# State rotation of a diagonal state-space branch in two chunks of 128 steps, with one phase table for all states

**Profiler page.** How to read it: one execution, slowest core, us unless ns; L and a number is a source line. 1 busy time by engine, 2 the same in 40 slices (tenths; PEclk the granted TensorE clock), 3 DMA queues, 4 the chain that set the end, 5 groups by cost and what they waited for, 6 DMA issues and landing times.

```text
span 1748.7 us, 24006 instructions
## 1 busy us (share of the span) xinstructions
PE 1659.9 (95%) x9104; PEld 1448.4 (83%) x9104; DVE 1353.8 (77%) x1142; ACT 1059.3 (61%) x960; POOL 259.0 (15%) x315
## 2 busy tenths in 40 slices
PE   6979998999899989699999999999999999999996
PEld 6979887999799988588888888888888888888885
DVE  6997456454479766488898998987988988988986
ACT  6545425344446443376776776776777777767774
POOL 2977500000164850000000000000000000000000
PEclk9999998999899999799999999999999999999998
DMA  7433353565444235689999999999999999999992
GB/s 202 153 97 97 110 168 123 191 192 178 136 146 136 87 103 169 216 323 346 359 363 339 356 360 348 359 364 346 351 360 346 352 369 343 355 355 356 352 373 98
DMA packets 236514, 453.78 MB, mean 259 GB/s; under 512 B 12842, under 2 KB 86858, under 8 KB 236442
## 3 DMA queue, kind: packets, MB, share of 16 engines
q1 hardware_dynamic: 235557, 451.51, 73.5%
q0 software_dynamic: 608, 1.21, 0.3%
q10 hardware_dynamic: 277, 0.08, 0.0%
HBM read 451.72 MB, written 1.05 MB: 259 GB/s over the span
## 4 chain that ended last, share of the span: by engine, by line
PE 72%; DVE 14%; POOL 6%; issue 4%; ACT 3%; DMA 1%; SPq 0%; DVEq 0%; ACTq 0%; POOLq 0%
PE bank L1314 21%; PE bank L1316 21%; PE bank L1315 21%; PE bank L1310 6%; DVE conv_acc L1010 3%; DVE raw_lo L867 2%; PE bank L1589 1%; DVE arena L975 1%; DVE unit_lo L1148 1%; POOL arena L509 1%; POOL arena L510 1%; ACT unit_hi L781 1%; ACT raw_hi L577 1%; DMA arena<-in_w_in 1%; DVE arena L964 1%
## 5 line engine op out<-in xcount | busy, mean ns | idle before, releaser
L1148 DVE TENSOR_TENSOR unit_lo<-arena,unit_hi 128x2048 fp32r<-128x2048 f32 x336 | 764.3, 2289 | 126.7 <-ACT unit_hi L781 126.0
L781 ACT ACTIVATE unit_hi<-arena 128x2048 fp32r<-128x2048 f32 x336 | 643.9, 1919 | 214.0 <-PE bank L1316 214.0
L1314 PE MATMUL bank<-unit_hi,picked_hi 128*128 128x512 f32 x896 | 354.5, 396 | 1.7 <-DVE unit_lo L1148 1.6
L1316 PE MATMUL bank<-unit_hi,picked_lo 128*128 128x512 f32 x896 | 349.6, 390 | 0.0
L1315 PE MATMUL bank<-unit_lo,picked_hi 128*128 128x512 f32 x896 | 348.9, 389 | 0.0
L1314 PE MATMUL bank<-hT_hi,raw_hi 128*128 128x256 f32 x960 | 279.8, 291 | 19.3 <-DVE raw_lo L867 12.2
L1315 PE MATMUL bank<-hT_lo,raw_hi 128*128 128x256 f32 x960 | 276.3, 288 | 0.0
L1316 PE MATMUL bank<-hT_hi,raw_lo 128*128 128x256 f32 x960 | 276.2, 288 | 0.0
L867 DVE TENSOR_TENSOR raw_lo<-arena,raw_hi 128x2048 fp32r<-128x2048 f32 x83 | 198.1, 2391 | 100.2 <-ACT raw_hi L577 99.4
L1314 PEld LDWEIGHTS bank<-hT_hi,raw_hi 128*128 128x128 f32 x960 | 189.3, 197 | 22.6 <-issue 13.6
L1314 PEld LDWEIGHTS bank<-unit_hi,picked_hi 128*128 128x128 f32 x896 | 168.2, 188 | 38.2 <-DVE unit_lo L1148 4.6
(11 more groups left out here) (317 smaller groups left out, 1897.5 us busy)
## 6 DMA issues: line engine op xcount, KB each, us to landing
arena<-in_moe_w_gate SPq DMA_DIRECT2D x112, 1024.0 KB, 6.8
arena<-in_moe_w_up SPq DMA_DIRECT2D x112, 1024.0 KB, 7.2
arena<-in_moe_w_down SPq DMA_DIRECT2D x112, 1024.0 KB, 6.7
arena<-in_w_in SPq DMA_DIRECT2D x42, 1024.0 KB, 5.2
arena<-in_ffn_w_gate SPq DMA_DIRECT2D x11, 1024.0 KB, 5.3
arena<-in_ffn_w_up SPq DMA_DIRECT2D x11, 1024.0 KB, 5.3
arena<-in_ffn_w_down SPq DMA_DIRECT2D x11, 1024.0 KB, 5.0
arena<-in_w_o SPq DMA_DIRECT2D x8, 1024.0 KB, 5.0
```

Source lines behind the costliest of these rows:

```text
L781: act.activation(unit_hi[:, q], unit_raw[:, r], ACT.Copy).then_inc(g["split_hi"], 1)
L1148: dve.tensor_tensor(unit_lo[:, q], unit_raw[:, r], unit_hi[:, q].bitcast(F32), ALU.subtract).then_inc(g["split_lo"], 1)
L1314: pe.matmul(o, lhs_hi, rhs_hi, start=first, stop=False)
L1316: return pe.matmul(o, lhs_lo, rhs_hi, start=False, stop=last)
```

**Starting point.**

- time, median of 3 (lowest to highest): 1750.74 us (1749.82 to 1750.83)
- the profiled execution's time, and its span: 1750.76 us, 1748.7 us
- busy: PE, PEld, DVE, ACT, POOL: 1659.9, 1448.4, 1353.8, 1059.3, 259.0 us
- POOL and DVE busy in 577 to 610 us: 29.32, 22.71 us
- one `f_right` operation on VectorE in the first layer, 56.74 us: 0.42 us
- mean granted TensorE clock, whole span: 0.975 of full

**Task.**

```python
def s5_ssm(u, ...):                        # branch B
    lam, dt = lax.complex(a_re, a_im), jnp.exp(log_dt)[:, None]
    a_bar = jnp.exp(lam * dt)
    b_bar = ((a_bar - 1.0) / lam)[..., None] * b
    bu = jnp.einsum('blgh,gph->blgp', uf, b_bar)
    xs[t] = a_bar * xs[t - 1] + bu[t]       # an associative_scan over 256 steps
    y = jnp.real(jnp.einsum('blgp,ghp->blgh', xs, c)) + d_skip * uf
    ...                                     # gelu, GLU

def fox_attention(q, k, v, logf):          # branch A, 8 heads
    F = jnp.cumsum(logf)
    s = q @ k.T * scale + F[query] - F[key]
    ...                                     # causal softmax, times v
```

**Patch.** The phase table has 128 steps for all 8 tiles and is built once for each layer, with one doubling fewer. The steps 128 to 255 use the same phases. The scan runs in two chunks of 128 steps; between them the last state of the first chunk is multiplied by the 128th power of the rotation (four operations of 128x4 elements on VectorE) and is the start value of the second. `f_right` is made by ScalarE.

```diff
-        phase = ...[2 * HJ * T] "p (c j t)" t=T
+        phase = ...[2 * NJ * HT] "p (c j t)" t=HT          # HT = T // 2
+        def chunks(a):
+            return a.rearrange("p j (c t) -> p j c t", t=HT)
+        def phases(pair):
+            return [phase[:, c, 2 * pair:2 * pair + 2].rearrange("p j (o t) -> p j o t", o=1).to_broadcast([P, 2, 2, HT])
+                    for c in range(2)]
 # GpSimd
                 spread_matrices(0)
+                if l:
+                    pool.wait_ge(S_["dve_bu"], l * PER["dve_bu"])
+                ... memset of step 0; doublings while w < HT, over NJ tiles
+                spread_matrices(1)
                 for half in range(2):
-                    if l and half == 0:
-                        pool.wait_ge(S_["dve_bu"], l * PER["dve_bu"])
-                    if half:
-                        pool.wait_ge(S_["dve_bu"], l * PER["dve_bu"] + 2)
-                        pool.wait_ge(S_["pool_back"], l * PER["pool_back"] + 2)
-                    ... memset of step 0; doublings while w < T, over HJ tiles
-                    if half == 0:
-                        spread_matrices(1)
                     for q in range(2):
-                        c_, s_ = (phase[:, c, 2 * q:2 * q + 2] for c in range(2))
+                        c_, s_ = phases(pair)              # y_re, y_im, ta, tb as chunks()
 # ScalarE
+            def forget_right(l, grp):
+                act.wait_ge(S_["dve_f"], l + 1)
+                if grp:
+                    act.wait_ge(S_["pe_s"], l * PER["pe_s"] + 4)
+                for h in range(4):
+                    hd = 4 * grp + h
+                    act.activation(f_right[0:64, h], f_sum[:], ACT.Identity, scale=f_scale[:, hd:hd + 1],
+                                   bias=f_shift[:, hd:hd + 1]).then_inc(S_["act_right"], 1)
                     act.activation(v_sb[:, a], bank[a][:, :], ACT.Copy)
+                forget_right(l, 0)
 ...
                 exps(l, 0)
+                forget_right(l, 1)
                 gate_sigmoids(l, 1, 2)
 # VectorE
             def rotate(l, pair):
-                dve.wait_ge(S_["pool_phase"], l * PER["pool_phase"] + half + 1)
+                dve.wait_ge(S_["pool_phase"], l * PER["pool_phase"] + 1)
-                re, im = halves(4)[:, :], halves(5)[:, :]
-                c_, s_ = (phase[:, c, 2 * q:2 * q + 2] for c in range(2))
+                re, im = chunks(halves(4)), chunks(halves(5))
+                c_, s_ = phases(pair)
             def scan(l, pair):
-                for c in range(2):
-                    for a in range(2):
-                        j = l * NJ + 2 * pair + a
-                        y = state[:, c, 2 * q + a]
-                        step(dve.tensor_tensor_scan(y, sm[:, 3, j:j + 1].to_broadcast([P, T]), y, 0.0, ALU.mult, ALU.add), ...)
+                for chunk in range(2):
+                    if chunk:
+                        last = state[:, :, 2 * q:2 * q + 2, HT - 1]
+                        z_re, z_im = (rot_pow[:, c, 7, j:j + 2] ... .to_broadcast([P, 2, 2]) for c in range(2))
+                        step(dve.tensor_tensor(by_re, last, z_re, ALU.mult))
+                        step(dve.tensor_tensor(by_im, last, z_im, ALU.mult))
+                        step(dve.tensor_tensor(carry[:, 0], by_re[:, 0], by_im[:, 1], ALU.subtract))
+                        step(dve.tensor_tensor(carry[:, 1], by_re[:, 1], by_im[:, 0], ALU.add))
+                    for c in range(2):
+                        for a in range(2):
+                            y = state[:, c, 2 * q + a, chunk * HT:(chunk + 1) * HT]
+                            step(dve.tensor_tensor_scan(y, sm[:, 3, j + a:j + a + 1].to_broadcast([P, HT]), y,
+                                                        carry[:, c, a:a + 1] if chunk else 0.0, ALU.mult, ALU.add), ...)
                 step(dve.tensor_scalar(f_left[0:64], ...), S_["dve_f"])
-                forget_right(l, 0)
                 low_until(m0 + U_Q + 1)
 ...
                 scan(l, 1)
-                forget_right(l, 1)
                 low_until(m0 + U_G + 4)
 # TensorE, scores
-                pe.wait_ge(S_["dve_f"], l * PER["dve_f"] + 5 + 4 * grp)
+                pe.wait_ge(S_["dve_f"], l + 1)
+                pe.wait_ge(S_["act_right"], l * PER["act_right"] + 4 + 4 * grp)
```

More of the change, by code:

```diff
@@ L48, in hybrid_trunk @@
     HJ = NJ // 2
+    HT = T // 2
     PAD = CK - 1
@@ L82, in hybrid_trunk @@
         at += 24 * T
-        phase = arena[:, at:at + 2 * HJ * T].rearrange("p (c j t) -> p c j t", c=2, t=T)
+        phase = arena[:, at:at + 2 * NJ * HT].rearrange("p (c j t) -> p c j t", c=2, t=HT)
         at += 2 * HJ * T
@@ L225, in hybrid_trunk @@
                  "act_e_out dve_e_out pe_combined split_hi split_lo unit_used")
-        PER = dict(pe_f=1, act_qk=12, act_v=2, dve_fz=2, act_f=2, dve_f=9, act_u=2, act_cg=2, dve_cv=2,
-                   pool_mats=8, pe_mats=8, act_mats=8, pool_phase=2, pe_bu=4, dve_bu=4, dve_scan=4, pool_back=4,
+        PER = dict(pe_f=1, act_qk=12, act_v=2, dve_fz=2, act_f=2, dve_f=1, act_right=8, act_u=2, act_cg=2, dve_cv=2,
+                   pool_mats=8, pe_mats=8, act_mats=8, pool_phase=1, pe_bu=4, dve_bu=4, dve_scan=4, pool_back=4,
                    pe_y=2, dve_z=2, act_gelu=1, pe_glu=2, act_glu=1, dve_glu=1, act_gate=24,
@@ L489, in _ @@
                 spread_matrices(0)
-                for half in range(2):
-                    if l and half == 0:
-                        pool.wait_ge(S_["dve_bu"], l * PER["dve_bu"])
-                    if half:
-                        pool.wait_ge(S_["dve_bu"], l * PER["dve_bu"] + 2)
-                        pool.wait_ge(S_["pool_back"], l * PER["pool_back"] + 2)
[L497 to L518, removed]
-                    if half == 0:
-                        spread_matrices(1)
@@ new lines, in _ @@
+                if l:
+                    pool.wait_ge(S_["dve_bu"], l * PER["dve_bu"])
+                cs, sn = phase[:, 0], phase[:, 1]
+                link(pool.memset(cs[:, :, 0:1], 1.0))
+                link(pool.memset(sn[:, :, 0:1], 0.0))
+                w, n = 1, 0
+                while w < HT:
+                    z_re, z_im = (rot_pow[:, c, n, j0:j0 + NJ].rearrange("p (j o) -> p j o", o=1)
+                                  .to_broadcast([P, NJ, w]) for c in range(2))
+                    tmp = [back_flat[:, a * NJ * w:(a + 1) * NJ * w].rearrange("p (j t) -> p j t", t=w)
+                           for a in range(2)]
+                    link(pool.tensor_tensor(tmp[0], cs[:, :, 0:w], z_re, ALU.mult))
+                    link(pool.tensor_tensor(tmp[1], sn[:, :, 0:w], z_im, ALU.mult))
+                    link(pool.tensor_tensor(cs[:, :, w:2 * w], tmp[0], tmp[1], ALU.subtract))
+                    link(pool.tensor_tensor(tmp[0], cs[:, :, 0:w], z_im, ALU.mult))
+                    link(pool.tensor_tensor(tmp[1], sn[:, :, 0:w], z_re, ALU.mult))
+                    last = pool.tensor_tensor(sn[:, :, w:2 * w], tmp[0], tmp[1], ALU.add)
+                    w, n = 2 * w, n + 1
+                    if w < HT:
+                        link(last)
+                    else:
+                        last.then_inc(S_["pool_phase"], 1)
+                        pool.wait_ge(S_["pool_phase"], (l + 1) * PER["pool_phase"])
@@ L524, in _ @@
                         pool.wait_ge(S_["dve_scan"], l * PER["dve_scan"] + pair + 1)
-                        y_re, y_im = (state[:, c, 2 * q:2 * q + 2] for c in range(2))
-                        c_, s_ = (phase[:, c, 2 * q:2 * q + 2] for c in range(2))
-                        ta, tb = back_tmp[:, 0], back_tmp[:, 1]
+                        y_re, y_im = (chunks(state[:, c, 2 * q:2 * q + 2]) for c in range(2))
+                        c_, s_ = phases(pair)
+                        ta, tb = chunks(back_tmp[:, 0]), chunks(back_tmp[:, 1])
                         link(pool.tensor_tensor(ta, y_im, s_, ALU.mult))
@@ L958, in rotate @@
                     dve.wait_ge(S_["pe_y"], l * PER["pe_y"] + 1)
-                re, im = halves(4)[:, :], halves(5)[:, :]
-                c_, s_ = (phase[:, c, 2 * q:2 * q + 2] for c in range(2))
+                re, im = chunks(halves(4)), chunks(halves(5))
+                c_, s_ = phases(pair)
                 y_re, y_im = (state[:, c, 2 * q:2 * q + 2] for c in range(2))
-                step(dve.tensor_tensor(rot_tmp[:, 0], re, c_, ALU.mult))
-                step(dve.tensor_tensor(rot_tmp[:, 1], im, s_, ALU.mult))
+                step(dve.tensor_tensor(chunks(rot_tmp[:, 0]), re, c_, ALU.mult))
+                step(dve.tensor_tensor(chunks(rot_tmp[:, 1]), im, s_, ALU.mult))
                 step(dve.tensor_tensor(y_re, rot_tmp[:, 0], rot_tmp[:, 1], ALU.add))
-                step(dve.tensor_tensor(rot_tmp[:, 0], im, c_, ALU.mult))
-                step(dve.tensor_tensor(rot_tmp[:, 1], re, s_, ALU.mult))
+                step(dve.tensor_tensor(chunks(rot_tmp[:, 0]), im, c_, ALU.mult))
```

(20 more changed lines are left out.)

**Forecast.** Prediction: in both mixers TensorE's projection units, VectorE's low parts and extras, and the state chain bound the time; about 3 us from the first layer and 4.5 to 5.5 from the second, together 8, gave 1743 us, range 1736 to 1749.

**After the run.** The edit hardly moved the run time (-0.28%).

| | before | with the change |
|---|---|---|
| time, median (lowest to highest), 10 runs each | 1749.86 us (1748.24 to 1750.83) | 1744.57 us (1744.22 to 1746.71) |
| ratio, 95% interval | | 0.9972 [0.9963, 0.9982] |
| span of the profiled execution | 1748.7 us | 1742.7 us |
| first mixer: start to the residual add | 262.21 us | 259.48 us |
| second mixer: from the residual add that ends the dense stage to its own | 247.66 us | 243.82 us |

The kernel became 5.3 us faster, 0.28%. The last three lines come from the starts of VectorE's residual adds in the timeline (before: 262.21, 462.38, 710.04; after: 259.48, 459.27, 703.09). They give 2.73 and 3.84 us in the two mixers, and 0.57 us back elsewhere; the mixers in this sense include their last projections and end at 262 and 710 us before. Of the four small operations of the carry two have 128x4 elements and two 128x2.

What follows compares the result with a forecast made beforehand.

Steps and rivals of the forecast that it cites:

- TensorE's projection units, VectorE's order and the state chain hand the end to each other: The two mixer stages: the change acts only there; projection units, low parts with hand-ordered extras, and rotate-to-output-product chain set the end.
- The second phase table is mostly hidden: Each layer's GpSimd build, about 33 us: TensorE is busy throughout; removal gives only VectorE's 2.55 us wait before rotation 2.
- The second group of f_right: Second layer, 4.46 us leaving VectorE after the first group's 4.02: TensorE earlier by 2.13 us idle, plus 1 to 2 further on.
- The chunked scan costs 1.2 us a pair: Each pair's scan on VectorE: 0.4 us fixed cost plus 4 x 0.2 us carry; 4.8 us a layer, partly on the chain.
- ScalarE's new work or the broadcast phases could turn the result round: Mixers: rotations and turn-backs some 0.3 us slower each, high parts delayed; takes back 8 us, adds 5: 1756 us; slower 0.06.
- The sum: Both mixers: second layer 4.5 to 5.5 us earlier, first about 3 us, together 8 us.

**Why the prediction came out right in sum and wrong in two of its terms.**

The kernel went from 1749.86 to 1744.57 us; 1743 us was forecast. The cause of the measured outcome: the change takes away two things that both held up the second half of the mixer, the second phase table on GpSimd and `f_right` on VectorE, and pays for it with slower scans. With the same whole scans as before the change is worth 22.9 us (1726.31 us against 1749.18 us); cutting each scan into two chunks with a carry costs 18.3 us of it (1744.57 us). Each of these sizes can be off by 1 to 2 us, as the kernels ran in different series and a kernel's own runs lie up to 5 us apart.

- **TensorE's projection units, VectorE's order and the state chain hand the end to each other.** Right. Outside the two mixers the traces before and after agree within 0.6 us (1238.83 and 1239.40 us). Inside, in the first layer before, TensorE waited 5.74 us for a low part (the low half of a split weight unit, made by VectorE) and VectorE 2.51 us for the table; with both waits gone VectorE waited 3.68 us for the second scores.
- **The second phase table is mostly hidden; taking it away gives the 2.55 us that rotation 2 waited for it.** Right in kind as long as `f_right` stays on VectorE, and about half the size: the forecast gave 5.1 us for two layers, and the kernel before without its second build took 10.8 us less by the medians and 8.1 us by the traced runs; in the first layer its trace has rotation 2 (VectorE's rotation of pair 2) earlier by 2.93 us, and the last output product shorter by 1.3 us, at a higher clock. But the step took the table by itself. With `f_right` gone from VectorE, rotation 2 waited 8.09 us for the table, and taking the table away as well was worth 20.1 us (1746.45 to 1726.31 us).
- **The second group of f_right, 4.46 us of VectorE, would give 1 to 2 us further on.** This step failed. The price was sought in the wrong place. Behind this group stood the low part of a weight unit for which TensorE waited, 5.74 us in the first layer and 2.12 us in the second, and TensorE reached the second scores only after it. Moving `f_right` alone brought the second scores 6.3 us forward in the first layer (156.13 to 149.84 us). Putting this one group back on VectorE made the changed kernel 13.5 us slower (1758.08 us): in the first layer TensorE's unit started 4.1 us later and, at a granted clock that fell to 0.50 behind the wait, took 2.7 us longer (8.55 for 5.84 us). The prediction looked at the wait of 2.13 us ahead of the first group and did not follow the second group to the wait of 5.74 us, which the first layer's trace showed.
- **The chunked scan costs 1.2 us a pair.** This term failed in size twice. The prediction named pairs 0, 1 and 3 of each layer as lying on the chain, and its sum gave back one, 1.2 us a layer; measured are 18.3 us for the two layers by the medians (1744.57 against 1726.31 us with whole scans), and 7.0 and 7.7 us by the two traces. The scan of a pair takes 4.66 us for 2.87, so 1.8 us: the short scans cost 0.45 us each where half of a whole one is 0.36 us, four small operations take 0.78 us, and the second four scans, with a start value from a tile, 0.51 us each. The three pairs were the right ones: in the first layer pairs 0 and 1 put the second half 3.8 us back, pair 3 adds 2.8 us, 0.97 of them because GpSimd's turn back of pair 2 runs beside its scan, and pair 2 adds only 0.4 us, as VectorE waited behind it for ScalarE anyway (2.69 us with whole scans, 0.89 us with the change). In the second layer it is 3.7 us at the second scores, 6.8 us at the end of the scan of pair 3, and 0.9 us more in the last output product. The remaining 3 to 4 us of the 18.3 us lie outside these sums, most of them between the traced runs and the medians, and were not taken apart.
- **ScalarE's new work or the broadcast phases could turn the result round.** They did not. Where nothing runs beside them, the rotation's six operations keep their 0.69 us and a turn-back operation takes 1.29 us with the change for 1.27 us before. ScalarE's group takes 2.09 us, and TensorE waits 2.39 us for the sigmoids behind it in the first layer, where it waited 1.11 us before.
- **The sum.** It took about 10.4 us of gain (8 us and the 2.4 us given back) where the removals give 22.9 us, and 2.4 us of price where the scans cost 18.3 us. The two errors nearly cancel, and only that luck kept the time close.

TensorE's clock adds to some of its waits, and not in proportion to their length. Its last output product of the first layer, 16 matmuls behind a wait of 4.08 us, took 6.72 us before and 5.41 us with the change, which is 1.3 of the 2.73 us that the first mixer became shorter; no run shows that the change is the reason for this part. With whole scans it took 5.41 us behind a wait of 2.12 us. In the second layer it took 6.11 us before, 6.35 us with the change, and 3.72 us in the changed kernel without the carry, behind a wait of 3.63 us. The busy times of the last two (PE, PEld, DVE, ACT, POOL, then the granted clock):
```profile
637.20:643.40 6.20, 6.20 (x17) 5.03 (x18) 0.00 (x0) 0.00 (x0) 0.00 (x0) 0.57 0.03 9
```
```profile
630.10:633.70 3.60, 3.60 (x17) 3.19 (x18) 0.00 (x0) 0.00 (x0) 0.00 (x0) 1.00 0.20 67
```
The product is the same; the granted clock of 0.57 (for the most part 1.2 GHz) against 1.00 (2.4 GHz) makes 2.6 us. The Trainium skill, "TensorE: Matmul & The Clock Gate", Part 1 (The HAM clock gate), says that the throttled rate is the default and activity releases it; the rows agree, as each stretch at the lower level that is shown here stands behind a wait of TensorE.

**What to carry to other kernels.**

Two removals that each look small can be worth far more together when one hides behind the other: moving `f_right` alone gave 2.7 us and dropping the second table alone 10.8 us, both 22.9 us. So ask for each engine's wait what stands next behind it once that wait is gone. In an engine whose order is fixed by hand, price an operation by the wait of the engine that needs what stands behind it, and not by its own length: 4.4 us of VectorE in each of two layers cost 13.5 us here, part of it through TensorE's clock. And before a loop is cut into chunks, count the operations: half the length is not half the time (a scan of 128 steps took 0.45 us, one of 256 steps 0.72 us). Then count only the loops on the chain: of four equally longer scans one hid behind another wait.

**What the runs showed of the hardware.**

- A GpSimd operation and some operations of VectorE stretch each other when they run side by side. A VectorE tensor_tensor of 128x512 elements with both inputs in SBUF takes 0.69 us alone and 1.72 us while GpSimd turns a pair back; the same operation with one input in PSUM kept 0.69 us throughout. `f_right`, one input of 64x256, took 0.42 us alone and about 1.1 us beside the turn back, whose operations take 1.27 us; GpSimd's own operation beside the low part took 3.20 us. The Trainium skill, "SBUF — State Buffer", section "Who interferes with whom", says that the two engines share one port pair as an exclusive lock: a VectorE instruction with two SBUF inputs contends with a GpSimd instruction that reads SBUF, and so does one in a two-port mode, where the first to issue holds the pair for its whole instruction. The rows with two SBUF inputs and those with one in PSUM agree; `f_right` would have to be in a two-port mode, which no run here shows; alone it took as long as a maximum over 256 elements read from PSUM (0.42 us).
- So an operation taken off VectorE need not shorten VectorE's work by its length. With `f_right` gone the turn back fell on the low parts and taps instead. The three low parts and twelve taps behind the scan of pair 1 took 14.5 us before in the second layer (570.57 to 585.10 us) and 17.8 us with the change (564.03 to 581.80 us), and as long with whole scans and `f_right` moved alone. With the 4.46 us of `f_right` the stretch went from 19.0 to 17.8 us, only 1.2 us. The gain lay in the order: the first low part, for which TensorE waited, was ready 7.8 us after the scan of pair 1 before and 2.3 us after it with the change:
```profile
564.03 2.29 DVE L880 TENSOR_TENSOR raw_lo<-arena,raw_hi 128x2048 fp32r<-128x2048 f32 x1
566.24 5.84 DVE L1028 SCALAR_TENSOR_TENSOR conv_acc<-conv_in,cols,conv_acc 128x256 f32<-128x256 f32 x4
```
- A VectorE operation on 128x4 elements takes 0.16 us. A scan of 128 steps takes 0.45 us, of 256 steps 0.72 us (a quarter of the 1.80 and 2.87 us of four), and one of 128 steps that takes its start value from a tile 0.51 us. The Trainium skill, "VectorE: DVE Perf Modes", section "The TRN2 errata — SBUF-src ops pay a fixed extra latency per instruction", gives for an fp32 tensor_tensor add (N+151)/0.96 ns; an estimate by it for N = 4 is 0.161 us, and the row's 0.16 us agrees.
